# The experts' down weights on ACT's DMA queue instead of SP's

### Which function is being tuned?

```python
def expert_block(args):
    xb, e = args
    gate, up = jnp.split(xb @ w_up[e], 2, axis=-1)
    return (jax.nn.silu(gate) * up) @ w_down[e]
# w_up (32, 2048, 1024), w_down (32, 512, 2048), all float32
```

### Which lines change?

SP's turn loses the two down loads. ACT's turn gains them at its head: in every turn but the first, ACT waits until both down chunks of the turn before have been used, and issues both loads, before it waits for the up products.

```diff
@@ -1720,9 +1720,6 @@ SP
                 for n in range(UP):
                     sp.wait_ge(sem["up_used"], (i - 1) * UP + n + 1)
                     W.load_up(sp, expert, n)
-                for n in range(DOWN):
-                    sp.wait_ge(sem["down_used"], (i - 1) * DOWN + n + 1)
-                    W.load_down(sp, expert, n)
             turns(sp, turn)
@@ -1784,6 +1781,11 @@ ACT
         @block.scalar
         def _(act):
             def turn(i, expert, row, first):
+                if not first:
+
+                    act.wait_ge(sem["down_used"], i * DOWN)
+                    for n in range(DOWN):
+                        W.load_down(act, expert, n)
                 act.wait_ge(sem["up_used"], (i + 1) * UP)
```

### Where does the old version spend its time?

How to read it: one execution, slowest core, us unless ns; L and a number is a source line. 1 busy time by engine, 2 the same in 40 slices (tenths; PEclk the granted TensorE clock), 3 DMA queues, 4 the chain that set the end, 5 groups by cost and what they waited for, 6 DMA issues and landing times. The chain is left out here.

```text
span 2980.7 us, 31664 instructions
## 1 busy us (share of the span) xinstructions
PE 2493.3 (84%) x11946; PEld 1560.4 (52%) x11947; DVE 834.7 (28%) x1255; ACT 616.5 (21%) x956; POOL 579.2 (19%) x634
## 2 busy tenths in 40 slices
PE   6999979999999999879974877777777777777996
PEld 5777757876787777557752222222222222223775
DVE  3222222555365446423232100010100010103234
ACT  3156651122122313212220000000000000003232
POOL 2022215554455345300001000000000000001011
PEclk9999989999999999969986989899999988998998
DMA  6222302111111110005235999999999999996321
GB/s 242 79 74 63 85 18 76 31 38 29 33 34 33 33 30 23 2 17 210 85 125 190 398 395 394 398 400 398 398 398 393 394 396 400 398 398 247 104 81 61
DMA packets 224757, 566.14 MB, mean 190 GB/s; under 512 B 32312, under 2 KB 121272, under 8 KB 202200
## 3 DMA queue, kind: packets, MB, share of 16 engines
q1 hardware_dynamic: 213960, 515.11, 46.4%
q0 software_dynamic: 5616, 33.42, 3.8%
q10 hardware_dynamic: 5120, 16.78, 1.4%
HBM read 529.89 MB, written 35.39 MB: 190 GB/s over the span
## 5 line engine op out<-in xcount | busy, mean ns | idle before, releaser
L1759 PE MATMUL moe_ps<-moe_w_up,moe_x_T 128*64 128x512 f32 x2048 | 535.6, 674 | 178.4 <-DMA moe_w_up<-in_w_up 167.1
L1759 PEld LDWEIGHTS moe_ps<-moe_w_up,moe_x_T 128*64 128x64 f32 x2048 | 155.7, 153 | 534.5 <-issue 373.8
L1778 PE MATMUL moe_ps<-moe_w_down,moe_hid_T 128*64 128x512 f32 x1024 | 250.6, 643 | 19.1 <-DVE moe_hid_T L1817 16.5
L1814 DVE TENSOR_TENSOR moe_hid<-moe_sig,moe_ps 128x256 f32<-128x256 f32 x32 | 13.5, 421 | 701.5 <-ACT moe_sig L1788 701.5
L940 PE MATMUL mix_ps<-norm_high,mix_w_high 128*128 128x512 f32 x432 | 194.0, 449 | 11.4 <-POOL mix_w_low L1374 9.4
L1733 POOL DMA_DIRECT2D moe_ids<-token_table x32 | 17.4, 543 | 822.7 <-PE moe_ps L1747 819.4
L940 PE MATMUL mix_ps<-norm_low,mix_w_high 128*128 128x512 f32 x432 | 170.8, 395 | 0.0
L940 PE MATMUL mix_ps<-norm_high,mix_w_low 128*128 128x512 f32 x432 | 170.7, 395 | 0.0
L1788 ACT ACTIVATE moe_sig<-moe_ps 128x256 f32<-128x256 f32 x32 | 12.3, 383 | 743.5 <-PE moe_ps L1759 743.5
L1778 PEld LDWEIGHTS moe_ps<-moe_w_down,moe_hid_T 128*64 128x64 f32 x1024 | 74.5, 147 | 174.5 <-issue 139.1
L1374 POOL TENSOR_TENSOR mix_w_low<-mix_w_rkv,mix_w_high 128x512 fp32r<-128x512 f32 (+1 forms) x108 | 146.2, 1354 | 15.7 <-POOL mix_w_high L1372 0.2
(11 more groups left out here) (350 smaller groups left out, 4268.3 us busy)
## 6 DMA issues: line engine op xcount, KB each, us to landing
moe_w_up<-in_w_up SPq DMA_DIRECT2D x128, 2048.0 KB, 28.6
moe_w_down<-in_w_down SPq DMA_DIRECT2D x64, 2048.0 KB, 27.2
mix_w_rkv<-in_w_in SPq DMA_DIRECT2D x52, 512.0 KB, 3.9
attn_w_qk<-in_w_in SPq DMA_DIRECT2D x16, 1024.0 KB, 5.7
out_weights<-in_w_out SPq DMA_DIRECT2D x16, 1024.0 KB, 5.2
expert_rows<-moe_y ACTq DMA_DIRECT2D x64, 256.0 KB, 6.3
gate_weights<-in_ple_gate SPq DMA_DIRECT2D x16, 1024.0 KB, 5.5
values_weights<-in_w_in SPq DMA_DIRECT2D x8, 1024.0 KB, 15.2
```

Source lines behind the costliest of these rows:

```text
L1759: ins = pe.matmul(ps[64 * c:64 * c + 64, 2, :].rearrange("p (a f) -> p a f", a=2), x_T[:, k, :], cols[:, :, c, :], start=(k == 0), stop=(k ...
L1778: ins = pe.matmul(ps[64 * c:64 * c + 64, 4 + b, :], hid_T[:, f % 2, f // 2, :], w_d[:, n, s, (2 * c + b) * BANK:(2 * c + b + 1) * BANK], s ...
L1814: signal(v, v.tensor_tensor(hid[:], sig[:], ps[:, 2, 0:F // 2], ALU.mult), sem["gated"], i + 1)
```

### How long did it take before?

| what | before |
|---|---|
| time, median of 3 | 2983.34 us |
| span of the profiled execution (one of its own) | 2980.7 us |
| PE busy | 2493.3 us, 84% |
| up products (L1759), busy / idle before them | 535.6 us / 178.4 us, 167.1 of it for the up weights |
| down products (L1778), busy / idle before them | 250.6 us / 19.1 us, 2.5 of it for the down weights |
| up load, from issue to landing, median | 28.6 us |
| down load, from issue to landing, median | 27.2 us |
| store of half an expert's rows (256 KB), issue to landing | 6.3 us |
| bytes by the queue of SP (q1) | 515.11 MB |
| bytes by the queue of ACT (q10) | 16.78 MB |

### Faster or slower?

Change in run time: +1.4%.

The changed kernel took 3027.51 us (median of 4, 3022.88 to 3032.86) against 2983.6 us (2982.4 to 2987.35): 43.9 us more, ratio 1.0145, 95% interval 1.0132 to 1.0158. The profiled execution has a span of 3022.2 us, 41.5 us over that of before. The last copy of a result in the experts' stage (ACT, `moe_y`) starts at 2742.55 instead of 2702.25 us, so the loss is in this stage.

The account below looks back on a forecast made before the run. The prediction took the DMA engines to set the pace of the experts' stage, at 396 GB/s. It summed 2983.3 + 9.9 (tail) + 1.5 (first-turn idling), less some overlap, to about 2993 us, range 2975 to 3006.

Parts of the forecast that it names:

- Equal bytes, so turns of an even 34.3 us: Experts' stage: each turn still moves 13.6 MB at 396 GB/s, so turns keep their 34.3 us.
- The up queue never runs dry after the first turn: Experts' stage: up loads cover the 5 us by which down loads go out later, except in the first turn.
- The engines idle for 1.5 us in the first turn: First turn: the next expert's up loads take about 21 us from first issue, leaving DMA engines idle about 1.5 us.
- The downs at half the rate, 21 us for both: Each turn: the downs' 4 MB, at half the rate, take some 21 us and arrive before the down phase.
- A longer tail, 9.9 us, because the fourth up chunk lands last: Last turn: the fourth up chunk's products, the gating and both down chunks follow the last byte, 9.9 us more.
- ACT's issue, 3 to 5 us a load, fits into ACT's idle time: ACT's turn: issuing, 3 to 5 us per load on SP, fits into ACT's 24 us idle before the sigmoid.
- The way to the other side, two queues that keep the engines fuller: Experts' stage: 1.5% more bandwidth over 1,060 us gives back 16 us, for 2977 us; faster by over 0.2%: chance 0.19.

Follow-up runs that it names:

- the split without gathers: Kernel before, with down loads on ACT's queue, each issued once its chunk was used, and gathers removed from the second turn on: 2911.48 us.

### Why was the prediction wrong?

The prediction was 2993 us (2975 to 3006) for a measured 3027.5 us: slower, as forecast, but 43.9 us instead of 10, and outside the range. The main cause is that the down loads are on a second queue, whose packets the DMA engines take by turns with those of SP's queue and POOL's gather, in a stage whose pace the DMA engines set: the rate fell from 396 to 384 GB/s over the same 1,060 us, and the last copy of a result came 40.3 us later. It is not only that the loads go out later. With the downs moved to ACT's queue but issued as early as before, the kernel took 3005.0 us, 22.7 more than the kernel before; with the downs issued late but left on SP's queue it took 2983.3 us, 1.0 more, within the uncertainty. Late issue costs only where there are two queues: another 21.3 us (43.91 − 22.65, each against its own runs of the kernel before).

- **Equal bytes, so turns of an even 34.3 us.** This step failed, and it is more than the whole miss. The prediction took fixed bytes at a fixed rate. The turns became 35.6 us on average instead of 34.1, mostly short and long ones by turns (30.6 and 41.5 us in the two read), and 30 turns came to 47.1 us more; the first copy came 1.8 us earlier and the last turn was 5.0 us shorter, which leaves the 40.3. The rate was not fixed: it is 396 GB/s only as the mean of about 410 and some 245 while POOL gathers a turn's rows (64 rows of 8 KB). With two load queues instead of one beside the gather, about every third packet is its own instead of every second: 8.3 us from issue to landing became 10.6. With the gathers taken out of both kernels the difference is 25.0 us instead of 43.9, so 19.0 us are there only with the gathers.
- **The up queue never runs dry after the first turn.** This step failed too. With the downs out of it, SP's queue gets through the up loads earlier, and at the head of 11 of the 15 short turns it has run out while ACT is still copying, storing and issuing: in one of them 332 GB/s over 4 us, and in a turn with the gathers removed 237 GB/s over 5 us. Late issue on one queue shows 407 to 415 GB/s at this place in all 30 turns, and two queues with early issue 408 to 429. In the runs without gathers, late issue on the second queue adds 12.3 us (2923.8 against 2911.5 us).
- **The engines idle for 1.5 us in the first turn.** This did not come: in no us from 1647 to 1656 was the DMA share under 0.91 or the rate under 381 GB/s.
- **The downs at half the rate, 21 us for both.** The share was wrong. The queues get equal numbers of packets, the downs' are 8 KB and the ups' 4 KB, so downs get two thirds of the bytes. Between 2055 and 2060 us of the changed kernel ACT's queue moved 181 packets and 1.44 MB, SP's 168 and 0.67 MB. With the down loads cut into packets of 4 KB the share was half, and there the kernel took 3080.5 us, with PE waiting 269.0 us for down weights.
- **A longer tail, 9.9 us, because the fourth up chunk lands last.** The mechanism is seen only where the gathers are out and the downs go out early on ACT's queue: there the last transfer is the fourth up chunk, with its products, the gating and both down chunks behind it, the rate over the stage is the same 414 GB/s as on one queue, and the kernel takes 12.6 us more, 2.3 of them because TensorE's granted clock was at 0.50 for those products. In the changed kernel this step failed too. Its last turn is a short one: the four up chunks are there at its start, the downs, issued at 2718.5 us, are the last bytes, and PE does not wait for them either. The last copy comes some 10.5 us behind the last bytes instead of some 4, because PE still has the turn's products to do. That the size, some 6 us, is near the forecast is luck.
- **ACT's issue, 3 to 5 us a load, fits into ACT's idle time.** Right that it does not matter, but the size was wrong: a down load's issue took a median of 0.4 us on ACT's queue, where it had taken 3.5 us on SP's. In the turn read, both together took 0.96 us.
- **The way to the other side, two queues that keep the engines fuller.** It did not come. Without gathers and with early issue, one queue and two both move 414 GB/s. The Trainium skill, in "DMA: Bandwidth & Descriptors", section "Issuing engines are not separate DMA queues", has the transfers of all issuing engines on the same 16 DMA engines; the two equal rates agree.

By runs, and not by places in the changed kernel's trace, the 43.9 us are made up of 12.6 for the split without gathers (there it is tail), 12.3 for late issue on top of it, and 19.0 that are there only with the gathers, of which about half falls on the split (10.0) and half on the late issue (8.9). PE's longer waits also lower its granted clock, from a mean of 0.91 to 0.88 over these 1,060 us; no run separates what this adds.

The Trainium skill, in "DMA: Bandwidth & Descriptors", section "Queues, rings and completion order", says that each DMA engine goes round the queues that have work, a whole packet from each, and that such a packet is typically 9 to 17 descriptors. The traces agree as far as counts go: 50, 48 and 49 of the profile's packets (single pieces of 4 or 8 KB) from three queues in 4 us, 181 and 168 from two in 5 us. How many of them an engine takes from one queue before it goes on, no run here shows.

### What carries over to other kernels?

Where the DMA engines set the pace, a second queue added no bandwidth (414 GB/s either way, without gathers); it takes away the order in which the bytes arrive, and with it the guarantee that what is needed next comes next. Put loads that are needed in a known order on one queue, and look at what stands in it at the moment at which the other's transfers are issued. A mean rate over a stage hides stretches at other rates: before a rate is used to price a change, ask which traffic makes the slow stretches, and whether the change makes that traffic last longer.

### What did the runs show of the hardware?

POOL's gather slows every queue's packets while it runs beside them. Worked out from the window of 2049 to 2053 us of the changed kernel (share times 16 engines times the length of the window, over the packets), a gather packet of 8 KB took 0.52 us, a down packet of 8 KB 0.53 and an up packet of 4 KB 0.26; from 2055 to 2060 us, with no gather, a down packet took 0.31 and an up packet 0.16. The gather is not slow by itself: in the stage behind the experts a gather of the same kind is nearly alone (419 packets, 3.08 MB, a share of 96.9% in 8 us: 0.30 us a packet). The 16.3 MB of gathers that were left out in the kernel before are worth 40 us at 411 GB/s, and it became 83.5 us faster. Why the packets slow each other, no run here tells; two load queues beside each other, without a gather, do not.

A DMA share near 1 does not mean the full rate: 384, 396 and 414 GB/s all stood at 1.01 or 1.02, and where ACT's queue had just started and had the engines nearly alone, with packets of 4 KB, a share of 0.97 to 1.00 moved 205 to 258 GB/s.
